# Hybrid trunk kernel: the shift blocks of the first norm go to TensorE, the other modulation blocks leave the output projection, and the norm sums end in PSUM

## The chip, the core and the metric

One core of a Trainium2 chip runs the whole kernel. The metric is the device time in microseconds (us). Three timed runs of the kernel before gave 2037.04, 2032.70 and 2032.36 us, median 2032.7. Short names: PE is TensorE (PEld its weight loads), DVE is VectorE, ACT is ScalarE, POOL is GpSimd, SP is the engine that issues most transfers; an "SPq" or "POOLq" is the queue of that engine.

## The reference

Two layers over 512 tokens (256 of context, 256 latent), width 1024. Cut to what the change touches:

```
mod_l = silu(c)     @ w_ada[l] + b_ada[l]        # 6 x 1024 numbers: shift, scale, gate, twice
mod_c = silu(c_ctx) @ w_ada[l] + b_ada[l]        # the same for the context tokens
rms_norm(x, w) = x * rsqrt(mean(x * x) + EPS) * w
u = modulate(rms_norm(h, norm_w[l, 0]), mod[0], mod[1])     # h * (1 + scale) + shift
z = u @ w_in[l]
y = concat(gated linear recurrence(z), pooling(z)) @ w_out[l]
h = h + mod[2] * y                                          # gated residual
v = modulate(rms_norm(h, norm_w[l, 1]), mod[3], mod[4])
h = h + mod[5] * (swiglu(v) or top-2-of-8 experts(v))
```

Output: the latent tokens after a last norm.

## The kernel before

Features lie on the 128 partitions: h is 8 k-tiles of 128 features x 512 tokens. Every fp32 weight and activation is split in two (w_hi by ACT, w_lo by DVE, 1024 columns at a time, four slots NS), and a product is three matmuls of 512 columns (`mm3`, lines 1239 to 1241). Weights stream by SP in units of 1 MB into two raw slots, each freed when DVE has split it (`lo_done`).

The modulation vectors come in blocks of 128 outputs: 48 a layer, 96 in all. `ada` (line 815) makes one block on DVE: two passes over 128 x 1024 weights (transposed, so outputs lie on partitions), one against silu(c_ctx) and one against silu(c), each with a reduction that adds the bias (line 829). Their order is the list ADA_SEQ. The first 16 (shift and scale of each k-tile of the first norm) are loaded by SP into eight units, the rest one at a time by POOL (`ada_loads`, line 1210) into two halves of one raw slot. Where a block is made is written out by hand: 4 + 2 + 10 in `first` (line 872), one in each of the seven levels of both scans (`fill0`, `fill1`), two in each of the first five of the eight steps of the output projection (line 1042), and the rest in the feed-forward part.

The order of work on every engine is that of the code; semaphores join the engines. At the start PE broadcasts c (line 1260), ACT takes silu, then squares x; POOL adds the squares of the eight k-tiles (`sums`, line 1199), PE sums them over the partitions (`stats`, line 1243: weights are the squares, the moving operand one column), DVE adds EPS and takes the reciprocal, ACT the root, DVE makes a diagonal, PE broadcasts it (`spread`). Then, k-tile by k-tile, DVE makes gain, scaled u32, two modulation blocks, u_lo and a w_lo, and PE does 24 matmuls (8 banks x 3).

After that come the two scans over seven levels (PE: state products of 64 columns, line 1371, and between them a part of a projection), the head norm, and the output projection: two blocks in one pair of banks, then six blocks that alternate between two banks, each waiting for the h step two blocks before (line 1478). The h step is `gated` (line 771).

## Time and profile before

| | |
|---|---|
| profiled execution | 2030.97 us, span 2029.2 us |
| PE busy | 1883.9 us (93%), 9116 matmuls |
| DVE busy | 1596.3 us (79%) |
| ACT busy | 1074.5 us (53%) |
| POOL busy | 88.5 us (4%) |
| matmul lines of `mm3` in the chain that ended last | 20% + 20% + 20% of the span |

The times in the rows are microseconds from the start of the span. An engine's busy time says little where stages differ in what limits them, so the rows below are read stage by stage: who is idle, and what ended the idle time. A matmul of fp32 operands (not of the split type fp32r) stands in the trace as two records. In the first 45 us the column of the granted clock reads 1.00 whatever the records' durations; there the durations are read.

### The profile page before, as it was taken

To read this page: it belongs to the slowest core of one execution; us is meant where nothing else is said; L and a number is where in the kernel's file an instruction comes from. 1 tells how busy PE (TensorE), PEld (TensorE's weight loads), DVE (VectorE), ACT (ScalarE), POOL (GpSimd) and SP (SyncE) were. 2 spreads that over 40 slices of the span, in tenths; PEclk is the share of its full clock that TensorE was granted. 3 is DMA by queue.
4 is the path that set the end of the run, shared out by engine and by line. 5 is a ranking of instruction groups with operands and counts; after the bars stand their busy time and mean duration, and the time that the engine had idled before them with its cause. 6 is when DMAs were issued, how large, how long until landed. Compare 5 with 4: busy or idle time off the path is not lost.

```text
span 2029.2 us, 25993 instructions
## 1 busy us (share of the span) xinstructions
PE 1883.9 (93%) x9116; PEld 1576.2 (78%) x9116; DVE 1596.3 (79%) x1930; ACT 1074.5 (53%) x1237; POOL 88.5 (4%) x119
## 2 busy tenths in 40 slices
PE   3899985799999999997899999999999999999996
PEld 1788874588887877897788888888888888888885
DVE  7885775676777736566698998989989899898996
ACT  3312131322223224124587887878878788787884
POOL 2000001110100010001000000000000000000001
PEclk9999998799999999999799999999999999999998
DMA  6322222265554513115399898988979889898992
GB/s 275 113 104 85 88 104 94 93 211 202 189 189 171 180 63 125 63 68 208 130 375 345 343 364 315 375 341 345 375 303 375 339 347 360 316 370 344 345 366 92
DMA packets 72641, 481.39 MB, mean 237 GB/s; under 512 B 8193, under 2 KB 8449, under 8 KB 19329
## 3 DMA queue, kind: packets, MB, share of 16 engines
q1 hardware_dynamic: 61058, 438.59, 56.5%
q0 software_dynamic: 11520, 41.95, 6.2%
q8 instruction: 40, 0.66, 0.1%
q14 instruction: 23, 0.19, 0.0%
HBM read 479.46 MB, written 1.05 MB: 237 GB/s over the span
## 4 chain that ended last, share of the span: by engine, by line
PE 88%; DVE 6%; issue 3%; POOL 1%; ACT 1%; DMA 1%; SPq 0%; DVEq 0%; POOLq 0%; ACTq 0%
PE bank L1239 20%; PE bank L1241 20%; PE bank L1240 20%; PE bank L1619 5%; PE bank L1620 5%; PE bank L1622 5%; PE bank L1371 4%; PE bank L1561 2%; PE bank L1573 1%; PE bank L1587 1%; POOL arena L1206 1%; DVE spill L829 1%; DVE arena L744 1%; DVE w_lo L735 1%; DVE raw L829 1%
## 5 line engine op out<-in xcount | busy, mean ns | idle before, releaser
L744 DVE TENSOR_TENSOR w_lo<-raw,w_hi 128x1024 fp32r<-128x1024 f32 x452 | 543.7, 1223 | 61.3 <-ACT w_hi L490 40.5
L490 ACT ACTIVATE w_hi<-raw 128x1024 fp32r<-128x1024 f32 x452 | 472.8, 1061 | 99.0 <-PE bank L1241 74.6
L1239 PE MATMUL bank<-w_hi,u_hi 128*128 128x512 f32 x1008 | 403.1, 400 | 2.0 <-DVE u_lo L744 1.5
L1239 PE MATMUL bank<-u_hi,w_hi 128*128 128x512 f32 (+1 forms) x912 | 352.7, 387 | 56.0 <-DVE h L771 26.4
L1241 PE MATMUL bank<-w_hi,u_lo 128*128 128x512 f32 x1008 | 394.1, 391 | 0.0
L1240 PE MATMUL bank<-w_lo,u_hi 128*128 128x512 f32 x1008 | 392.6, 390 | 0.0
L1240 PE MATMUL bank<-u_lo,w_hi 128*128 128x512 f32 (+1 forms) x912 | 348.1, 382 | 0.0
L1241 PE MATMUL bank<-u_hi,w_lo 128*128 128x512 f32 (+1 forms) x912 | 347.7, 381 | 0.0
L744 DVE TENSOR_TENSOR w_lo<-arena,w_hi 128x1024 fp32r<-128x1024 f32 x224 | 272.3, 1224 | 13.8 <-ACT w_hi L490 2.0
L490 ACT ACTIVATE w_hi<-arena 128x1024 fp32r<-128x1024 f32 x224 | 237.6, 1061 | 71.2 <-PE bank L1622 52.2
L477 ACT ACTIVATE w_hi<-raw 128x1024 fp32r<-128x1024 f32 x130 | 136.2, 1055 | 220.0 <-PE bank L1241 194.2
L1239 PEld LDWEIGHTS bank<-u_hi,w_hi 128*128 128x128 f32 x912 | 176.2, 193 | 97.2 <-issue 35.7
L735 DVE TENSOR_TENSOR w_lo<-raw,w_hi 128x1024 fp32r<-128x1024 f32 x130 | 158.4, 1224 | 97.5 <-ACT w_hi L477 97.4
L1241 PEld LDWEIGHTS bank<-w_hi,u_lo 128*128 128x128 f32 x1008 | 189.3, 188 | 40.6
L1239 PEld LDWEIGHTS bank<-w_hi,u_hi 128*128 128x128 f32 x1008 | 189.5, 188 | 38.8 <-issue 1.7
L1240 PEld LDWEIGHTS bank<-w_lo,u_hi 128*128 128x128 f32 x1008 | 189.8, 188 | 37.1
L1241 PEld LDWEIGHTS bank<-u_hi,w_lo 128*128 128x128 f32 x912 | 175.6, 193 | 32.5
L1240 PEld LDWEIGHTS bank<-u_lo,w_hi 128*128 128x128 f32 x912 | 176.0, 193 | 31.3 <-issue 0.2
L1619 PE MATMUL bank<-w_hi,u_hi 128*128 128x512 f32 x448 | 176.2, 393 | 11.9 <-DVE u_lo L744 11.9
L1620 PE MATMUL bank<-w_lo,u_hi 128*128 128x512 f32 x448 | 174.7, 390 | 0.0
L1622 PE MATMUL bank<-w_hi,u_lo 128*128 128x512 f32 x448 | 138.2, 390 | 0.0
L829 DVE CUSTOM_DVE_ANT_0 spill<-raw,vec 128x1024 bf16<-128x1024 f32 x82 | 104.9, 1279 | 26.3 <-DMA raw<-in_ada 26.3
(165 smaller groups left out, 1772.0 us busy)
## 6 DMA issues: line engine op xcount, KB each, us to landing
raw<-in_ms SPq DMA_DIRECT2D x226, 1024.0 KB, 5.6
arena<-in_ms SPq DMA_DIRECT2D x112, 1024.0 KB, 5.8
raw<-in_ws SPq DMA_DIRECT2D x68, 1024.0 KB, 4.8
raw<-in_ada POOLq DMA_DIRECT2D x80, 512.0 KB, 3.8
arena<-in_ada SPq DMA_DIRECT2D x7, 1024.0 KB, 17.2
h<-in_xt SPq DMA_DIRECT2D x2, 1024.0 KB, 10.5
raw<-in_ada SPq DMA_DIRECT2D x1, 1024.0 KB, 25.0
out_lat<-arena SPq DMA_DIRECT2D x2, 512.0 KB, 2.6
```

What stands on the lines that cost most here:

```text
L477: nc.scalar.activation(shaped(w_hi[:, j % NS, :], strided), half_of(raw[:, u % NR, :], half, strided), ACT.Copy).then_inc(hi_done, 1)
L490: nc.scalar.activation(w_hi[:, (S0["moe"] + s) % NS, :], half_of(m_slot(n % NRM), s % 2, 0), ACT.Copy).then_inc(hi_done, 1)
L735: nc.vector.tensor_tensor(shaped(w_lo[:, j % NS, :], strided), half_of(raw[:, u % NR, :], half, strided), shaped(w_hi[:, j % NS, :], strid ...
L744: return nc.vector.tensor_tensor(out, a, b, op)
L829: ins = nc.vector.tensor_tensor_reduce(spent, ada_buf(n), c_b[:, s_, :], 1.0, vec[:, b0:b0 + 1], ALU.mult, ALU.add, mod[:, l, blk, s_:s_ + 1])
L1239: mm(out, lh, rh, start=start, stop=False)
L1240: mm(out, lh, rl, start=False, stop=False)
L1241: return mm(out, ll, rh, start=False, stop=stop)
L1371: ins = mm(SB[2 * (L % 2) + g][:, t * 64:(t + 1) * 64], ks[:, ti * 128:(ti + 1) * 128], seg(qp, ti, 1, m, qh), start=True, stop=True)
L1619: mm(B[6 + nb][:], lh, wh[:, cc], start=first, stop=False)
L1620: mm(B[6 + nb][:], lh, wl[:, cc], start=False, stop=False)
L1622: ins = mm(B[6 + nb][:], ll, wh[:, nb * 512:(nb + 1) * 512], start=False, stop=final)
```

## The change

Three parts. First, the eight shift blocks of the first norm are computed on PE: their weights come untransposed (`ada_p`) in four 1 MB units and are the stationary operand, and silu of the two c vectors, laid on partitions (`c_col`), is the moving operand of two columns; eight k-tiles add up in a bank, DVE adds the bias. Second, the other blocks are placed anew: the eight scale blocks one per k-tile, four behind the loop, two in each of the first two levels of both scans and one in the other five, two beside the state sums of the first scan, none in the output projection; POOL loads them into four slots (two of them in the space that held the squares), and into two from block ADA_WIDE = 25 on. Third, a norm's sum: POOL adds seven squares instead of eight, PE adds the last one in PSUM (in the first norm PE adds all eight and POOL none); EPS is the bias of ACT's root, and DVE's reciprocal follows it. The first x transfers are issued ahead of the modulation weights.

```diff
-ADA_FIRST = 2 * KT
-ADA_SEQ = [(0, w * KT + kt) for kt in range(KT) for w in range(2)]
+V_BADA, V_NORM, V_LB, V_HNW, V_PSC, V_FIN, V_C = 0, 96, 128, 144, 152, 160, 168
+V_ROWS = V_C + 2 * KT
+
+
+ADA_PE = KT
+ADA_FIRST = KT
+ADA_SEQ = [(0, KT + kt) for kt in range(KT)]
 ADA_SEQ += [(0, b) for b in range(2 * KT, ADA_BLKS)] + [(1, b) for b in range(ADA_BLKS)]
 ADA_N = len(ADA_SEQ)
-ADA_GATE1, ADA_MOD2 = 3 * KT, 5 * KT
+ADA_GATE1, ADA_MOD2 = 2 * KT, 4 * KT
+SHIFT_BANK = (7, 5, 4, 3)
+ADA_LVL = [2, 2, 1, 1, 1, 1, 1]
+ADA_WIDE = ADA_FIRST + 4 + sum(ADA_LVL) + 2 + ADA_LVL[0]
...
+def ada_ring():
+
+    slot, load, free, last, uses = [], [], [], {}, {}
+    for n in range(ADA_FIRST, ADA_N):
+        s = (n - ADA_FIRST) % 4 if n < ADA_WIDE else n % 2
+        uses[s] = uses.get(s, 0) + 1
+        slot.append(s)
+        load.append(uses[s])
+        free.append(last.get(s, -1) + 1)
+        last[s] = n
+    return slot, load, free
...
-            load_ada(0)
-            load_ada(1)
+            def load_p(k):
+                sp.dma_start(p_unit[k].rearrange("p b k n -> p (b k n)"), ada_p[k]).then_inc(ada_p_in[k], 16)
+
+            def load_t(k):
+                sp.dma_start(t_unit[k], ada_t[k]).then_inc(ada_t_in[k], 16)
+
             for b in range(2):
                 sp.dma_start(h[:, 4 * b:4 * b + 4, :], xt[:, 4 * b:4 * b + 4, :]).then_inc(x_in[b], 16)
+            load_t(0)
+            load_p(0)
             load(0)
-            load_ada(2)
-            load_ada(3)
+            for k in range(1, KT // 2):
+                load_p(k)
+            load_t(1)
             load(1)
-            for k in range(4, KT):
-                load_ada(k)
+            load_t(2)
+            load_t(3)
...
             def root(n, c0):
-                act.wait_ge(inv_ready, n + 1)
-                nc.scalar.activation(stat[:, c0 // 128:NCH], stat[:, c0 // 128:NCH], ACT.Sqrt).then_inc(rstd_ready, 1)
+                act.wait_ge(mean_sq, n + 1)
+                nc.scalar.activation(stat[:, c0 // 128:NCH], B[6][:, c0 // 128:NCH], ACT.Sqrt,
+                                     bias=eps_t[:]).then_inc(rstd_ready, 1)
 
...
             def stats(n, c0):
 
                 ch = slice(c0 // 128, NCH)
-                dve.wait_ge(mean_sq, n + 1)
-                link(nc.vector.tensor_scalar(stat[:, ch], B[6][:, ch], EPS, None, ALU.add))
-                nc.vector.reciprocal(stat[:, ch], stat[:, ch]).then_inc(inv_ready, 1)
                 dve.wait_ge(rstd_ready, n + 1)
+                link(nc.vector.reciprocal(stat[:, ch], stat[:, ch]))
                 tt(ndiag[:, ch], ident.unsqueeze(1).broadcast_to((128, NCH - c0 // 128, 128)), bc(stat[:, ch], 128),
...
             def first():
 
-                dve.wait_ge(silu_ready, 4)
-                ada(4)
+                def shift(k):
+
+                    dve.wait_ge(shift_mm, k + 1)
+                    tt(mod[:, 0, 2 * k:2 * k + 2, :], B[SHIFT_BANK[k]][:, 0:4].rearrange("p (b s) -> p b s", s=2),
+                       bc(vec[:, V_BADA + 2 * k:V_BADA + 2 * k + 2], 2), ALU.add).then_inc(shift_ready, 1)
+
                 dve.wait_ge(const_in, 16)
                 stats(0, 0)
-                los(1)
-                ada(2)
-                los(1)
+                dve.wait_ge(silu_ready, 5)
+                ada(1)
+                shift(0)
                 dve.wait_ge(rs_ready, 1)
                 for kt in range(KT):
                     gain_of(0, 0, kt, kt + 1)
                     dve.wait_ge(x_in[kt // 4], 16)
                     mod_scaled(0, 0, 0, kt, rs_b)
-                    if kt + 3 < KT:
-                        ada(2)
+                    if kt == 0:
+                        for k in range(1, KT // 2):
+                            shift(k)
+                    if kt + 1 < KT:
+                        ada(1)
+                    dve.wait_ge(shift_ready, kt // 2 + 1)
                     mod_lo(0, 0, 0, kt)
+                    los(1)
+                for _ in range(2):
+                    ada(2)
                     los(1)
...
                     if l == 0:
-                        ada(1)
+                        ada(ADA_LVL[L])
...
-                    if l == 0 and ada_next[0] < ADA_MOD2:
-                        ada(min(2, ADA_MOD2 - ada_next[0]))
...
-            wo_ada = ADA_FIRST + 2 * LEVELS + 2
-            for n, c0 in enumerate((0, 0, 0, CTX, CTX)):
+                    i = n - ADA_FIRST
+                    if n == ADA_FIRST:
+                        pool.wait_ge(shift_ready, KT // 2)
+                        pool.wait_ge(mean_sq, 1)
+                    pool.wait_ge(ada_done, max(ADA_FIRST - 2, ADA_FREE[i]))
+                    pool.dma_start(ada_buf(n), ada_t[n // 2, :, (n % 2) * D:(n % 2 + 1) * D]).then_inc(ada_in[ADA_SLOT[i]], 16)
+
+            for n, c0 in ((1, 0), (2, 0), (3, CTX), (4, CTX)):
                 if n == 1:
-                    ada_loads(ADA_FIRST, wo_ada)
+                    ada_loads(ADA_FIRST, ADA_MOD2 + 2)
                 if n == 2:
                     ada_loads(ADA_MOD2 + 2, ADA_N)
                 for kt in range(1, KT):
-                    sums(n, c0, kt)
-                    if n == 1:
-                        ada_loads(min(wo_ada + 2 * (kt - 1), ADA_MOD2 + 2), min(wo_ada + 2 * kt, ADA_MOD2 + 2))
-                pool.nop().then_inc(sq_summed, 1)
+                    if kt < KT - 1:
+                        sums(n, c0, kt)
...
-                pe.wait_ge(sq_summed, n + 1)
-                for c in range(c0 // 128, NCH):
-                    ins = mm(B[6][:, c:c + 1], sq_sum[:, c * 128:(c + 1) * 128], ones_d[:, 0:1], start=True, stop=True)
-                ins.then_inc(mean_sq, 1)
+                def add(src, start, stop):
+                    for c in range(c0 // 128, NCH):
+                        ins = mm(B[6][:, c:c + 1], src[:, c * 128:(c + 1) * 128], ones_d[:, 0:1],
+                                 start=start and c == c0 // 128, stop=stop, skip_group_check=True)
+                    return ins
+
+                if n == 0:
+                    for kt in range(KT - 1):
+                        pe.wait_ge(sq_ready, kt + 1)
+                        add(sq[:, kt % 2], kt == 0, False).then_inc(sq_used, 1)
+                else:
+                    pe.wait_ge(sq_used, sq_count(n, KT - 1))
+                    add(sq_sum, True, False)
+                pe.wait_ge(sq_ready, KT * (n + 1))
+                add(sq[:, (KT - 1) % 2], False, True).then_inc(mean_sq, 1)
...
-                    pe.wait_ge(silu_ready, 4)
+                    pe.wait_ge(silu_ready, 5)
+                    for k in range(KT // 2):
+                        pe.wait_ge(ada_p_in[k], 16)
+                        for b in range(2):
+                            for kt in range(KT):
+                                ins = mm(B[SHIFT_BANK[k]][:, 2 * b:2 * b + 2], p_unit[k][:, b, kt, :], c_col[:, kt, :],
+                                         start=(kt == 0), stop=(kt == KT - 1))
+                        ins.then_inc(shift_mm, 1)
                     pe.wait_ge(rs_ready, 1)
+                    pe.wait_ge(shift_ready, KT // 2)
```

On PE, at the start of the program (bank is a PSUM bank; arena and raw are buffers in SBUF; x16 is sixteen matmuls), before and after:

```order
L1260 MATMUL bank<-raw,ones 128x512 x4
L1247 MATMUL bank<-ones_d,arena 128x1 x4
L1253 MATMUL bank<-arena,ones 128x512
L1239 MATMUL bank<-u_hi,w_hi 128x512
L1240 MATMUL bank<-u_lo,w_hi 128x512
```

```order
L1320 MATMUL bank<-raw,ones 128x512 x4
L1296 MATMUL bank<-ones_d,arena 128x1 x32
L1313 MATMUL bank<-arena,ones 128x512
L1401 MATMUL bank<-c_col,arena 128x2 x48
L1401 MATMUL bank<-c_col,raw 128x2 x16
L1288 MATMUL bank<-u_hi,w_hi 128x512
L1289 MATMUL bank<-u_lo,w_hi 128x512
```

The one-column matmuls go from 4 to 32, and 64 two-column matmuls now stand ahead of the first projection.

On DVE, the first k-tile of the first norm (ISA is a pass of a modulation block and the read of its sum, mod the modulation vectors), before and after:

```order
L839 SCALAR_TENSOR_TENSOR gain<-mod,vec 128x2
L790 SCALAR_TENSOR_TENSOR arena<-h,gain,arena 128x256 x2
L829 ISA spill,mod<-arena,raw,vec 128x1024
L829 ISA mod 128x1
L829 ISA arena,mod<-arena,raw,vec 128x1024
L829 ISA mod 128x1
L829 ISA spill,mod<-arena,raw,vec 128x1024
L829 ISA mod 128x1
L829 ISA arena,mod<-arena,raw,vec 128x1024
L829 ISA mod 128x1
L799 SCALAR_TENSOR_TENSOR u_lo<-arena,mod,u_hi 128x256 x2
L735 TENSOR_TENSOR w_lo<-raw,w_hi 128x1024
```

```order
L876 SCALAR_TENSOR_TENSOR gain<-mod,vec 128x2
L827 SCALAR_TENSOR_TENSOR arena<-h,gain,arena 128x256 x2
L783 TENSOR_TENSOR mod<-bank,vec 128x4 x3
L866 ISA spill,mod<-arena,raw,vec 128x1024
L866 ISA mod 128x1
L866 ISA arena,mod<-arena,raw,vec 128x1024
L866 ISA mod 128x1
L836 SCALAR_TENSOR_TENSOR u_lo<-arena,mod,u_hi 128x256 x2
L774 TENSOR_TENSOR w_lo<-raw,w_hi 128x1024
```

One modulation block is gone from the k-tile, and three bias additions, each waiting for a group of PE, stand ahead of the one that is left.

On DVE, one step of the output projection and the head of the next, before and after:

```order
L771 SCALAR_TENSOR_TENSOR h<-bank,mod,h 128x256 x2
L829 ISA spill,mod<-raw,vec 128x1024
L829 ISA mod 128x1
L829 ISA raw,mod<-raw,vec 128x1024
L829 ISA mod 128x1
L829 ISA spill,mod<-raw,vec 128x1024
L829 ISA mod 128x1
L829 ISA raw,mod<-raw,vec 128x1024
L829 ISA mod 128x1
L735 TENSOR_TENSOR w_lo<-raw,w_hi 128x1024
L771 SCALAR_TENSOR_TENSOR h<-bank,mod,h 128x256 x2
```

```order
L810 SCALAR_TENSOR_TENSOR h<-bank,mod,h 128x256 x2
L774 TENSOR_TENSOR w_lo<-raw,w_hi 128x1024
L810 SCALAR_TENSOR_TENSOR h<-bank,mod,h 128x256 x2
L774 TENSOR_TENSOR w_lo<-raw,w_hi 128x1024
```

The modulation passes are gone, and h step and w_lo follow each other.

## Rows read from the trace of the kernel before

**Rows 1.** Busy time by stretch: start:end, length, busy (records) per engine, granted clock, DMA share, GB/s
```profile
core 0: us, PE busy (x) PEld busy (x) DVE busy (x) ACT busy (x) POOL busy (x), PEclk, DMA share, GB/s
293.80:305.00 11.20, 11.20 (x50) 9.02 (x48) 5.84 (x10) 2.09 (x4) 0.00 (x0) 1.00 0.00 0
305.00:374.50 69.50, 42.95 (x146) 32.50 (x144) 38.48 (x62) 11.26 (x15) 13.38 (x16) 0.80 0.33 113
```
**Rows 2.** Waits of PE, 300 to 376 us: who for whom, total, times, longest
```profile
PE bank L1239 <- DVE h L771: 26.1, 6, 7.7
```
**Rows 3.** Timeline, output projection: start, duration, what [idle before <- releaser]
```profile
305.73 0.50 PE L1239 MATMUL bank<-u_hi,w_hi 128*128 128x512 f32 x1 [0.36 <-DVE h L771]
...
332.79 1.28 DVE L829 CUSTOM_DVE_ANT_0 spill<-raw,vec 128x1024 bf16<-128x1024 f32 x1 [6.91 <-DMA raw<-in_ada]
...
374.14 0.88 DVE L771 SCALAR_TENSOR_TENSOR h<-bank,mod,h 128x256 f32<-128x256 f32 x2 [4.76 <-PE bank L1241]
```
**Rows 4.** Timeline of the start, ACT and PE
```profile
12.52 1.15 ACT L500 ACTIVATE arena<-h 128x512 f32<-128x512 f32 x2 [2.17 <-DMA h<-in_xt]
...
27.86 1.84 PE L1247 MATMUL bank<-ones_d,arena 128*128 128x1 f32 x8 [18.14 <-POOLq L1226]
31.20 2.08 PE L1253 MATMUL bank<-arena,ones 128*128 128x512 f32 x2 [1.50 <-DVE arena L744]
44.99 0.77 PE L1239 MATMUL bank<-u_hi,w_hi 128*128 128x512 f32 x1 [11.72 <-DVE u_lo L799]
```
**Rows 5.** Waits of PE, 44 to 100 us
```profile
PE bank L1239 <- DVE u_lo L799: 17.7, 4, 11.7
```
**Rows 6.** Timeline of the first FFN norm, ACT and PE
```profile
375.18 0.61 ACT L500 ACTIVATE arena<-h 128x512 f32<-128x512 f32 x1
...
377.75 1.81 PE L1247 MATMUL bank<-ones_d,arena 128*128 128x1 f32 x8 [3.65 <-POOLq L1226]
```
**Rows 7.** Additions on POOL (line 1206): duration ns least/median/most, first and last start
```profile
L1206 POOL TENSOR_TENSOR arena<-arena x30: 722/1290/2125, 16.2 to 2014.1; 128x512 f32<-128x512 f32 x18, 128x256 f32<-128x256 f32 x12
```
**Rows 8.** Timeline of PEld in the scan's output products
```profile
276.69 1.20 PEld L1399 LDWEIGHTS bank<-arena 128*128 128x128 f32 x10
```
**Rows 9.** Weight loads in two stretches of the head norm: length, busy (records), clock, DMA
```profile
285.30:285.50 0.20, 0.20 (x4) 1.00 2.86 328
...
285.70:285.90 0.20, 0.20 (x2) 0.50 0.30 82
```
**Rows 10.** Timeline of DVE, one k-tile of the first norm
```profile
45.90 0.15 DVE L839 SCALAR_TENSOR_TENSOR gain<-mod,vec 128x2 f32<-128x2 f32 x1
...
46.88 1.28 DVE L829 CUSTOM_DVE_ANT_0 spill<-arena,raw,vec 128x1024 bf16<-128x1024 f32 x1
...
51.71 0.88 DVE L799 SCALAR_TENSOR_TENSOR u_lo<-arena,mod,u_hi 128x256 fp32r<-128x256 f32 x2
52.50 1.22 DVE L735 TENSOR_TENSOR w_lo<-raw,w_hi 128x1024 fp32r<-128x1024 f32 x1
53.64 0.15 DVE L839 SCALAR_TENSOR_TENSOR gain<-mod,vec 128x2 f32<-128x2 f32 x1
```
**Rows 11.** Timeline of DVE and PE from the first projection to the scan
```profile
91.04 0.62 DVE L891 CAST msk<-arena 128x896 uint8<-128x896 f32 x1
95.73 1.94 DVE L867 TENSOR_SCALAR arena<-arena,lb 128x512 f32<-128x512 f32 x4 [4.07 <-ACT arena L541]
...
99.16 1.23 DVE L901 TENSOR_SCALAR arena<-arena 128x2048 f32<-128x2048 f32 x1 [0.34 <-ACT arena L548]
100.42 2.29 DVE L744 TENSOR_TENSOR arena<-arena 128x2048 f32<-128x2048 f32 x1
...
103.28 0.94 PE L1359 MATMUL bank<-arena 128*128 128x128 f32 x7
```
**Rows 12.** Timeline of DVE, scan levels 2 and 3
```profile
129.74 2.70 DVE L744 TENSOR_TENSOR arena<-arena 128x1024 f32<-128x1024 f32 x3
...
138.78 2.56 DVE L744 TENSOR_TENSOR arena<-arena 128x1024 f32<-128x1024 f32 x3 [1.58 <-PE bank L1371]
```
**Rows 13.** Chain of waits, PE at scan level 3: start, duration, what
```profile
135.23 3.52 PE bank L1371 x32
```

More of the change, by code:

```diff
@@ L249, in bass_hybrid_trunk @@
         x_in = [sem(f"x_in{i}") for i in range(2)]
-        ada_first_in = [sem(f"ada_first_in{i}") for i in range(KT)]
-        ada_in = [sem(f"ada_in{i}") for i in range(2)]
+        ada_p_in = [sem(f"ada_p_in{i}") for i in range(KT // 2)]
+        ada_t_in = [sem(f"ada_t_in{i}") for i in range(KT // 2)]
+        ada_in = [sem(f"ada_in{i}") for i in range(4)]
+        shift_mm, shift_ready = sem("shift_mm"), sem("shift_ready")
         ada_done = sem("ada_done")
@@ L556, in mixer_proj @@
                 bk = B[2 + hh % 2]
+                if kind == "g" and l == 0:
+                    act.wait_ge(ada_done, ADA_WIDE)
                 if kind == "f0" or kind == "f1":
@@ L633, in mixer @@
                     nc.scalar.activation(sq_o[:, hh, c0:], o_t[:, hh, c0:], ACT.Square).then_inc(osq, 1)
-                act.wait_ge(oinv, l + 1)
-                nc.scalar.activation(stat[:], stat[:], ACT.Sqrt).then_inc(orstd, 1)
+                act.wait_ge(oms, HEADS * l + HEADS)
+                per_head = lambda ap: ap.rearrange("p (h c) -> p h c", h=HEADS)[:, :, c0 // 128:]
+                nc.scalar.activation(per_head(stat[:]), per_head(B[6][:, 0:HEADS * NCH]), ACT.Sqrt,
+                                     bias=eps_t[:]).then_inc(orstd, 1)
                 for hh in range(HEADS):
@@ L846, in _ @@
             nc.vector.memset(ones_hd[:], 1.0 / HD).then_inc(ones_ready, 1)
+            nc.vector.memset(eps_t[:], EPS).then_inc(ones_ready, 1)
             dve.wait_ge(vec_in, 16)
@@ L961, in mixer @@
                 los(1)
+                if l == 0:
+                    ada(1)
                 def states(d):
@@ L1019, in mixer @@
                 sv = stat[:].rearrange("p (h c) -> p h c", h=HEADS)
[L1020 to L1023 removed]
                 dve.wait_ge(orstd, l + 1)
+                link(nc.vector.reciprocal(sv[:, :, ch], sv[:, :, ch]))
                 for hh in range(HEADS):
```

68 lines of the change are left out of this document (36 added, 32 removed).

## The prediction

> **What bounds the kernel now.** I read the busy time by stage first, then the timeline of the stages that the edits touch, then the waits of TensorE (PE). The reader is to see that PE is the bound nearly everywhere, with two exceptions. One is the output projection of layer 0, from 305.0 to 374.5 us: PE is busy 42.95 of 69.5 us there, against all of the 11.2 us ahead of it [rows 1]. The waits name the reason: 26.1 us in six waits of PE for h, which VectorE (DVE) writes [rows 2]. DVE itself sits 6.91 us at a time until a modulation block has landed, because GpSimd (POOL) issues its load only after the sum of squares before it [rows 3]. The other is the start: the first projection matmul begins at 44.99 us [rows 4], and after it PE waits four times for u_lo, 17.7 us, of which 11.72 end at 44.99 and 6.0 come later [rows 4, 5].
>
> The sum is made against the profiled execution, 2030.97 us (span 2029.2 us); the median of the three timed runs is 2032.7, so 1.7 above it.
>
> **Part 1: output projection, modulation out (gain 35.4).** The ten modulation blocks and their ten loads leave this stage. What is left on PE are two blocks in a pair (unchanged) and six blocks of 24 matmuls. The pair's 48 matmuls take 11.1 us of the full-clock stretch [rows 1], 0.23 us each, so a block is 5.5. The first single block starts at 305.73 [rows 3] and needs only the h step of 0.87 ahead of it; six blocks are 33.0, so PE ends at 338.7 and the last h step at 339.6, where it ended at 374.14 + 0.88 = 375.0 [rows 3]. Gain 35.4. What is late next: a block needs w_hi from ScalarE (ACT, about 1), the h step (0.87) and w_lo from DVE (1.14), some 3 us, all inside the 5.5 of the block before, and four slots of split weights lie between; so PE remains the bound.
>
> **Part 2: norm sums.** In every norm the last addition leaves POOL, and PE takes the last square straight from ACT; one addition of EPS leaves the path too, and reciprocal and root change places. At the first FFN norm the last square ends at 375.79, and PE starts at 377.75 after POOL [rows 6]; it could start at 375.95, so 1.8 is gained and 0.2 on DVE. DVE's own w_lo and gain end about 2.7 after the last h step and would cover 0.3 of a larger gain, so I take 2.0. Three more norms have the same chain; POOL's addition has a median of 1.29 and a least of 0.72 [rows 7]. With its hand-over of 0.15 and the 0.2 on DVE that is 1.7, 1.7 and 1.1; the two head norms give 0.2 each. Together 4.9. Each norm adds one more group of eight weight-load pairs, but only the group on the last square stands on the path, as one group did before.
>
> **Part 3: the start (loss 13.0).** Before, ACT is free at 12.52 − 2.17 = 10.35 us and waits for x [rows 4]. Now x is the first large transfer, ahead of two of 1 MB that stood before it, so squares start at 10.4 and PE at 11.1 (if x came no sooner, all below is 2.1 later). PE now does 32 matmuls of one column. The trace shows each fp32 matmul as two records: four make the x8 group of 1.84 us [rows 4], so a pair of weight load and matmul is 0.23 with the last one's drain. I take 0.22 in a long stream: 64 pairs, 14.1 us, mean square at 25.2 (it was 29.70). From there to the end of the broadcast it was 33.28 − 29.70 = 3.58 [rows 4]; less 0.2 it ends at 28.6.
>
> Then come the shift blocks: 8 blocks x 8 k-tiles = 64 matmuls, 128 pairs, in PE's own queue ahead of the first projection. The trace has no matmul of two columns in this kernel. The bounds are the rows of short matmuls: 0.11 at the full clock (ten loads in 1.20) [rows 8] and 0.23 in the slow group [rows 4]. Which one? In the head norm the granted clock fell from 1.00 to 0.50 between 285.5 and 285.7 us, in the middle of an unbroken stream of one-column matmuls, and the loads went from four in 0.2 us to two [rows 9]. So such a stream did not keep 2.4 GHz, and 1.2 GHz is what I take: 128 x 0.22 = 28.2, end at 56.8. At 0.11 it would be 14.1. The last of the four unit loads is not the limit, as they queue among the first eight.
>
> DVE waits for all four shift groups at the first k-tile, before its next modulation block. Behind them stand: the addition of the bias (0.3), one modulation block (four passes of two blocks took 51.71 − 46.88 = 4.83, so 2.41), u_lo 0.79 and w_lo 1.14 [rows 10]. PE starts at 56.8 + 4.6 = 61.4 instead of 45.0: 16.4 later. ACT's part (u_hi) hides under the modulation block.
>
> From there the stage is quicker. A k-tile cost DVE 53.64 − 45.90 = 7.74 with two blocks [rows 10]; with one it is 5.33, below PE's 5.5, so the 6.0 of later waits go. From 44.99 to the first scan matmul at 103.28 [rows 11] PE has eight k-tiles and one more block; less the 6.0 these 58.3 become 52.3, so PE is ready at 113.7. But DVE has more left: w_lo for k-tile 0 ends at 61.3; six k-tiles are 32.0, the last without a block 3.9: 97.2. Four blocks moved behind the loop with two w_lo are 2 x (4.83 + 1.14) = 11.9: 109.1. Mask 0.62, four gates 1.94, w_lo 1.14: 112.7. The two start operations, 1.23 + 2.29, end at 116.3 [rows 11]. PE's scan waits for them, where it did not wait before: 116.3 − 103.3 = 13.0.
>
> **Part 4: the scans (loss 4.0).** Two levels of each scan now carry two blocks instead of one, 2.41 more each. At level 2 DVE is released without idle time (129.74), at level 3 after 1.58 idle [rows 12]: there is no slack at the first levels, though PE's own fill leaves 135.23 − 132.44 = 2.8 between the end of level 2's products on DVE and PE's need for them [rows 12, 13]. Two extra blocks are 4.8, so 2.0 comes through in each scan, once. The bounds are 0 and 4.8. The two blocks placed beside the state sums fall into idle time of DVE.
>
> **Sum.** −35.4 − 2.0 − 4.9 + 13.0 + 4.0 = −25.3: 2005.7 against the profiled execution and 2007.4 against the median. I predict 2006.5.
>
> **Rivals.**
>
> *PE reaches 2.4 GHz in the start.* For it: PE has no gap from 11 to 57 us, and the scans' short matmuls kept a full clock [rows 8]. Against it: the fall at 285.5 [rows 9], and the slow x8 group. The price is 28.2 − 14.1 = 14: about 1992; if the sums are fast as well, some 5 us less. Beside this stands the Trainium skill, "TensorE: Matmul & The Clock Gate", Part 1: the throttled clock is the default and sustained activity of the engine releases it. By that rule this unbroken stream would run fast and the rival's time would hold; the fall inside a busy stream speaks against counting such matmuls as activity.
>
> *Loads and matmuls in turn.* If the two-column matmuls don't overlap the next weight load, a pair costs twice 0.23: 192 pairs x 0.23 = 44 more, 2006.5 + 44 = 2051, slower than before. From 0.22 + 25.3/192 = 0.35 us a pair on, the change loses. For it: each matmul adds to the same bank and two columns hide nothing. Against it: eight loads and eight matmuls in 1.84 [rows 4]. The skill's same page, Part 3, "What overlaps and what doesn't", says that a weight load overlaps a matmul in flight only when their row groups differ, which would make this rival likely; this trace's x8 group, all on full rows, doesn't bear out such a price.
>
> *The output projection finds another bound.* If each of the six blocks waits for ScalarE, h step and w_lo in turn (3 each), up to 18 us of the 35 come back: about 2021. Against: four slots, and DVE without other work there.
>
> *The moved blocks don't hide.* POOL's queue issues their loads in order, now into four slots and at the end two. If a load arrived late at most of the 14 levels by 1 to 2 us, some 22 us would come back: about 2029, no change. For it: two blocks per level need two loads in 9 us. Against: a load waits only for its slot, four blocks back.
>
> **Chances.** Forecast 0.70, full clock 0.15, another bound in the output projection 0.08, in turn 0.04, moved blocks not hidden 0.03. The forecast's own range is 1999 to 2013 (scans 0 to 4.8 each, pairs 0.21 to 0.23, x late by 2.1, the norms' 6.9 from half to whole). For 8 in 10 I go down to the full clock: 1991 to 2016. Under 0.3% (6 us) a run of this kernel is no different from before; faster by more 0.92, within 0.04, slower 0.04.
>
> **What would show it.** Right: the one-column group of 64 records ends near 25 us, the two-column group of 128 near 57, the first projection matmul near 61, the scan's first matmul near 116 after a wait for DVE, six blocks of 5.5 without waits for h, and the last h step some 18 us earlier than before in the whole span. Wrong: 128 pairs in 14 us, or in over 45; waits of PE for w_lo in the output projection; waits of DVE for a load in the scans.

## The result and the profile after

The changed kernel took 2011.3 us (median of four runs, 2009.35 to 2013.47), the kernel before 2034.6 beside it (2032.36 to 2037.04): ratio 0.9887, 95% interval 0.9871 to 0.9902, so 23.2 us faster. Timed again beside two experiments it took 2008.0 against 2032.3, ratio 0.9882 (0.9866 to 0.9899). Its profiled execution took 2013.47 (span 2011.7) and was the longest of its four, that of before (2030.97) was shorter than any of its four timed ones, so the two traces differ by only 17.5 us of span. All differences of traces below add up to 17.5, not to 23.2.

The output projection by stretch (start:end, length, busy (records) of each engine, granted clock, DMA share, GB/s), which answers to [rows 1]:

```profile
318.60:329.80 11.20, 10.87 (x48) 8.65 (x47) 5.86 (x10) 2.60 (x4) 0.00 (x0) 1.00 0.00 0
329.80:363.70 33.90, 33.74 (x152) 28.00 (x152) 14.52 (x21) 11.00 (x15) 10.17 (x6) 1.00 0.26 92
```

PE is busy 33.74 of 33.9 us, at full clock. The wait of PE for h from 300 to 376 us (who for whom, total, times, longest), against 26.1 us in [rows 2]; PE's other waits in that window belong to the norms on either side:

```profile
PE bank L1288 <- DVE h L810: 0.4, 1, 0.4
```

The timeline of DVE there, last two h steps (start, duration, what, [idle before <- releaser]), against [rows 3]: one every 5.45 us, DVE idle 3.05 of them for PE, no modulation block between.

```profile
357.37 0.88 DVE L810 SCALAR_TENSOR_TENSOR h<-bank,mod,h 128x256 f32<-128x256 f32 x2 [3.04 <-PE bank L1290]
358.55 1.23 DVE L774 TENSOR_TENSOR w_lo<-raw,w_hi 128x1024 fp32r<-128x1024 f32 x1 [0.30 <-ACT w_hi L508]
362.82 0.88 DVE L810 SCALAR_TENSOR_TENSOR h<-bank,mod,h 128x256 f32<-128x256 f32 x2 [3.05 <-PE bank L1290]
```

The start on PE, against [rows 4]. Sums of one column, broadcast, shifts of two columns, and the first projection matmul, which waits for DVE's w_lo behind the shifts:

```profile
11.05 13.79 PE L1296 MATMUL bank<-ones_d,arena 128*128 128x1 f32 x64 [1.29 <-ACT arena L531]
26.23 2.07 PE L1313 MATMUL bank<-arena,ones 128*128 128x512 f32 x2 [1.40 <-DVE arena L783]
28.10 20.48 PE L1401 MATMUL bank<-c_col,arena 128*128 128x2 f32 x96
48.44 6.97 PE L1401 MATMUL bank<-c_col,raw 128*128 128x2 f32 x32
60.20 0.77 PE L1288 MATMUL bank<-u_hi,w_hi 128*128 128x512 f32 x1 [4.79 <-DVE w_lo L774]
```

The scans on PE: its first matmul, the products of level 0 and of level 3 of the first scan, and the head norm's sums behind both. [Rows 11] have the first at 103.28, [rows 13] the third with 3.52.

```profile
115.07 5.44 PE L1428 MATMUL bank<-arena 128*128 128x128 f32 x32 [3.94 <-DVE arena L783]
...
121.29 3.79 PE L1440 MATMUL bank<-arena 128*128 128x64 f32 x32 [0.78 <-DVE arena L783]
...
150.63 5.34 PE L1440 MATMUL bank<-arena 128*128 128x64 f32 x32 [1.53 <-DVE arena L783]
...
305.57 6.40 PE L1534 MATMUL bank<-ones_hd,arena 128*128 128x1 f32 x32 [1.53 <-ACT arena L670]
```

Within level 3 the granted clock goes to 0.50 (1.2 GHz) and stays there until 159.4, though PE is busy throughout. PE by microsecond (length, busy (records), granted clock, DMA):

```profile
152.00:153.00 1.00, 1.00 (x10) 0.79 0.00 0
153.00:154.00 1.00, 1.00 (x6) 0.50 0.00 0
...
159.00:160.00 1.00, 1.00 (x5) 0.79 0.00 0
160.00:161.00 1.00, 1.00 (x6) 1.00 0.81 123
```

The first FFN norm, against [rows 6]: PE starts on the last square 0.06 us behind ACT, with a full clock; h ends at 363.70 and the first FFN matmul begins at 371.81.

```profile
363.86 0.61 ACT L531 ACTIVATE arena<-h 128x512 f32<-128x512 f32 x1
364.53 1.05 PE L1296 MATMUL bank<-ones_d,arena 128*128 128x1 f32 x8 [0.96 <-ACT arena L531]
371.81 0.76 PE L1288 MATMUL bank<-u_hi,w_hi 128*128 128x512 f32 x1 [3.42 <-DVE u_lo L836]
```

Where the time went, by the times of the same events in both traces:

| stretch | before | after | difference |
|---|---|---|---|
| to the scan's first matmul | 103.28 | 115.07 | +11.8 |
| from there to level 0's products | 4.52 | 6.22 | +1.7 |
| from level 0 to the head norm's sums | 175.16 | 184.28 | +9.1 |
| head norm's sums to first single block | 22.77 | 24.26 | +1.5 |
| first single block to last h step's end | 69.29 | 33.87 | −35.4 |
| to the first FFN matmul | 11.53 | 8.11 | −3.4 |
| from there to the end | 1642.65 | 1639.89 | −2.8 |
| sum | | | −17.5 |

The 35.4 us were not waits alone. Before, PE was busy for 42.95 of 69.5 us at a granted clock of 0.80 [rows 1], here for 33.7 at 1.00 with the same six blocks: about 26 us of waits went, and 9 of slow matmuls with them.

### The profile page after: what moved, and what is told of

Read it like the earlier page. It is cut to its first block, busy times and chain, and to the rows that moved or that the text cites. A ratio compares the mean times of both kernels' runs of the same rounds, so it can differ in the third digit from the quotient of the medians.

```text
span 2011.7 us, 26366 instructions
## 1 busy us (share of the span) xinstructions
PE 1923.7 (96%) x9324; PEld 1620.1 (81%) x9324; DVE 1569.5 (78%) x1896; ACT 1075.0 (53%) x1238; POOL 72.9 (4%) x108
## 3 DMA queue, kind: packets, MB, share of 16 engines
HBM read 479.47 MB, written 1.05 MB: 239 GB/s over the span
## 4 chain that ended last, share of the span: by engine, by line
PE 89%; DVE 8%; issue 2%; ACT 1%; DMA 0%; POOL 0%; DVEq 0%; ACTq 0%; POOLq 0%
PE bank L1288 20%; PE bank L1290 20%; PE bank L1289 20%; PE bank L1688 5%; PE bank L1689 5%; PE bank L1691 5%; PE bank L1440 3%; DVE arena L783 2%; PE bank L1630 2%; PE bank L1642 1%; PE bank L1401 1%; PE bank L1656 1%; DVE w_lo L774 1%; DVE spill L866 1%; PE bank L1296 1%
## 5 line engine op out<-in xcount | busy, mean ns | idle before, releaser
L783 DVE TENSOR_TENSOR w_lo<-raw,w_hi 128x1024 fp32r<-128x1024 f32 x452 | 543.6, 1223 | 61.1 <-ACT w_hi L521 40.2
L1290 PEld LDWEIGHTS bank<-u_hi,w_lo 128*128 128x128 f32 x912 | 174.6, 191 | 31.8
L783 DVE TENSOR_TENSOR arena<-arena 128x1024 f32<-128x1024 f32 (+7 forms) x100 | 81.2, 859 | 51.5 <-PE bank L1440 51.0
```

The lines of the kernel that those rows point to most:

```text
L783: return nc.vector.tensor_tensor(out, a, b, op)
L1290: return mm(out, ll, rh, start=False, stop=stop)
```

## The experiments

The gain below the kernel before, timed in the same job, is given for each; the changed kernel's is 23.2 and 24.3. The interval of a ratio reaches some 3 us to either side.

**What of the 35.4 was the order on GpSimd?** The kernel before with one edit:

```diff
                 for kt in range(1, KT):
-                    sums(n, c0, kt)
                     if n == 1:
                         ada_loads(min(wo_ada + 2 * (kt - 1), ADA_MOD2 + 2), min(wo_ada + 2 * kt, ADA_MOD2 + 2))
+                    sums(n, c0, kt)
```

> The kernel before, with one edit: in the first FFN norm's loop on GpSimd the two loads of modulation blocks are issued ahead of the addition of squares instead of behind it. All ten blocks stay in the output projection on DVE. It asks what of the 35.4 us there was GpSimd's order. Theory A (DVE sat 6.91 us at a time for a block whose load GpSimd issued only behind the sum that waited for the h step, so the loop ran in turn): the loads go out one addition and one h step earlier, about 4.4 us less in each of five steps: 2013, 20 to 22 below 2034.8. Rival B (DVE's own work of two blocks a step and the slot that a load needs set the pace): 5 us or less gained, 2030 or more.

Measured: 2005.3 us, ratio 0.9859 (0.9843 to 0.9875), 29.4 below. This one exchange of two statements gains more than the whole change. Between the profiles of the two it is 25.8 (span 2003.4 instead of 2029.2), as the profiled execution of before was a short one. Its output projection on DVE:

```profile
312.01 1.22 DVE L735 TENSOR_TENSOR w_lo<-raw,w_hi 128x1024 fp32r<-128x1024 f32 x1
313.15 0.87 DVE L771 SCALAR_TENSOR_TENSOR h<-bank,mod,h 128x256 f32<-128x256 f32 x2
...
315.14 2.31 DVE L829 CUSTOM_DVE_ANT_0 raw<-raw,vec 128x1024 f32<-128x1024 f32 x1
...
320.93 0.86 DVE L771 SCALAR_TENSOR_TENSOR h<-bank,mod,h 128x256 f32<-128x256 f32 x2
...
350.96 0.88 DVE L771 SCALAR_TENSOR_TENSOR h<-bank,mod,h 128x256 f32<-128x256 f32 x2 [2.45 <-PE bank L1241]
```

DVE no longer idles for a load: an h step comes every 7.78 us, the length of its own work with two blocks, where PE needs 5.4, and PE's waits for h are down from 26.1 to 7.9. From the first single block (307.33) to the last h step's end (351.84) it takes 44.5 us, against 69.3 before and 33.9 after. So 24.8 of the 35.4 were the order of GpSimd's queue, and 10.6 DVE's work with two blocks a step. Theory A holds, and its estimate was too low. One pass took 2.31 us instead of 1.28: a GpSimd addition begins at 314.83 beside the pass that begins at 315.14, and the same pairing returns in each of the five steps with blocks but the first.

**The norms.** The changed kernel with GpSimd adding all eight squares again in the four later norms:

```diff
...
-                    pe.wait_ge(sq_used, sq_count(n, KT - 1))
-                    add(sq_sum, True, False)
+                    pe.wait_ge(sq_used, sq_count(n, KT))
+                    add(sq_sum, True, True).then_inc(mean_sq, 1)
+                    return
...
```

> The changed kernel, but in the four norms behind the first one GpSimd adds all eight squares and PE sums only its result, as the kernel before did; the EPS and root order stay as in the changed kernel. Theory A (the last addition of GpSimd and its hand-over stand on the path of each of these norms): the four norms give back 1.8 + 1.7 + 1.7 + 1.1, so 5 to 7 us: 2017. Rival B (something else ends last there, DVE's gain or w_lo): under 1.5 us in all, 2012.

Measured: 2013.7, ratio 0.9903 (0.9887 to 0.9920), 20.9 below, so 2.3 to 3.4 us slower than the changed kernel. By the medians that lies between the two theories, but they mix two stages. In its profile no fall of the clock lies between level 0 and the head norm, which took 179.4 us and not 184.3 (the falls are taken up below), while 1.6 us more than in the changed kernel's second profile went ahead of level 0. The norms lie behind the last h step. From its end to the end of the span it took 1652.1 us, the changed kernel in its second profile 1645.7 (the last h step of this kernel, then of that one; spans 2009.4 and 2006.2):

```profile
356.39 0.88 DVE L810 SCALAR_TENSOR_TENSOR h<-bank,mod,h 128x256 f32<-128x256 f32 x2 [3.04 <-PE bank L1289]
...
359.61 0.88 DVE L810 SCALAR_TENSOR_TENSOR h<-bank,mod,h 128x256 f32<-128x256 f32 x2 [3.05 <-PE bank L1290]
```

That is 6.4 us, inside theory A's 5 to 7. Of the nine experiments below with the new norms seven took 1645.6 to 1645.8 there, one 1644.8 and one 1649.1, and the changed kernel's first profile 1648.0: 3.0 is the least that two profiles give, and 6.3 to 6.5 what most give. In its first FFN norm PE waits for GpSimd as it did before:

```profile
359.95 1.87 PE L1295 MATMUL bank<-ones_d,arena 128*128 128x1 f32 x8 [3.61 <-POOL arena L1254]
```

From its first single block (323.41) to the first FFN matmul (368.67) it takes 45.26, against 41.98 in the changed kernel's profile and 42.64 in its second one: 2.6 to 3.3 are in this norm.

**What the shifts on PE cost.** Only the first of eight k-tiles of each shift block is computed (7/8 of each shift sum are left out):

```diff
-                            for kt in range(KT):
+                            for kt in range(1):
...
-                                         start=(kt == 0), stop=(kt == KT - 1))
+                                         start=True, stop=True)
```

> The changed kernel with the shift matmuls of the first of eight k-tiles only (seven eighths of that sum are left out), so 16 weight-load pairs instead of 128. My theory: the loss at the start is the stream of pairs at 0.213 us each, and all behind it waits for its end. 112 pairs fewer are 23.9 us: the first projection at 36.3 instead of 60.2, the whole at about 1987 to 1988 (2011.3 less 23.9). Rival: the loss is the wait for the units of weights, and the stage would wait for transfers that land up to 35 us: then less than 10 us come back, 2002 or more.

Measured: 1985.2, ratio 0.9750 (0.9734 to 0.9767), 49.6 below. The shifts took 2.56 + 0.99 us instead of 27.3, and the first projection matmul began at 36.25 instead of 60.20. The whole price of 112 pairs comes through to the end.

**Does a wider stream raise the clock?** 64 columns per shift matmul, of which one of each half is read:

```diff
...
-                                ins = mm(B[SHIFT_BANK[k]][:, 2 * b:2 * b + 2], p_unit[k][:, b, kt, :], c_col[:, kt, :],
+                                ins = mm(B[SHIFT_BANK[k]][:, 64 * b:64 * b + 64].rearrange("p (s r) -> p s r", s=2),
+                                         p_unit[k][:, b, kt, :], c_col[:, kt, :].unsqueeze(2).broadcast_to((128, 2, 32)),
```

> The changed kernel with 64 columns in each shift matmul instead of two (each of the two c columns repeated 32 times, the same result). Theory A: the granted clock follows how many columns PE streams, and a matmul of 64 columns hides under its weight load; the pairs go from 0.213 to about 0.11 after a slow beginning, 10 to 13 us less, about 2000. Theory B: the clock follows only whether PE has instructions, or the load alone sets the pair: no change, 2011. Theory C: more columns cost time, as a matmul and the next load take turns: 128 pairs longer by 0.05 to 0.1, 2018 to 2024.

Measured: 2006.8, ratio 0.9863 (0.9846 to 0.9879), 28.0 below. The shifts took as long as with two columns:

```profile
27.88 20.58 PE L1401 MATMUL bank<-c_col,arena 128*128 128x64 f32 x96
48.25 7.03 PE L1401 MATMUL bank<-c_col,raw 128*128 128x64 f32 x32
```

So neither the clock rose nor did the columns cost anything. Its gain of some 4 us lies behind: from level 0 (122.45) to the head norm (301.83) it took 179.4 us, not 184.3, as no fall of the clock came there. One came ahead of it: from the scan's first matmul to level 0 it took 7.5 us, the changed kernel 6.2 and, in its second profile, 4.6. PE from 120 to 282 us, this kernel:

```profile
120.00:282.00 162.00, 154.67 (x969) 1.00 0.28 97
```

and the changed kernel:

```profile
120.00:282.00 162.00, 154.67 (x939) 0.97 0.27 94
```

The same, with the first norm's sums at 64 columns too:

```diff
...
-                        ins = mm(B[6][:, c:c + 1], src[:, c * 128:(c + 1) * 128], ones_d[:, 0:1],
+                        w = 64 if n == 0 else 1
+                        ins = mm(B[6][:, c * w:(c + 1) * w], src[:, c * 128:(c + 1) * 128], ones_d[:, 0:w],
...
```

> As e2_wide, and the first norm's one-column sums on PE have 64 columns too. Theory A: the clock is at its upper level before the shifts begin; the sums end 4 to 6 us sooner, the broadcast is 1 us shorter, all shift pairs are 0.11: 16 to 20 us less than the changed kernel, about 1993. Theory B: no change, 2011. If ScalarE's squares limit the sums (0.63 and a hand-over per k-tile), 3 us less come from them.

Measured: median 2008.9, ratio 0.9879 (0.9859 to 0.9899), but its four runs were 1996.9, 2005.9, 2011.8 and 2013.3. The profiled one is the first, and in it the shifts ran at about twice the rate:

```profile
28.12 11.67 PE L1403 MATMUL bank<-c_col,arena 128*128 128x64 f32 x96
39.63 3.74 PE L1403 MATMUL bank<-c_col,raw 128*128 128x64 f32 x32
48.16 0.77 PE L1289 MATMUL bank<-u_hi,w_hi 128*128 128x512 f32 x1 [4.79 <-DVE w_lo L775]
```

That is 15.2 us for 128 pairs, 0.12 each on average. The first nine or so still follow each other every 0.21, the others every 0.11, so the price of the rival with the full clock (0.11 a pair) was right, and its condition can be met. But PE then waits 4.79 us for DVE, and the clock falls:

```profile
43.40:48.00 4.60, 0.00 (x0) 0.88 0.00 0
...
50.00:53.00 3.00, 3.00 (x9) 0.50 0.00 0
```

What the other three runs did was not profiled. Here the Trainium skill, "TensorE: Matmul & The Clock Gate", Part 1, holds in one half: the throttled clock is the default and activity releases it. PE starts at 1.2 GHz in every kernel profiled here (a pair of the first norm's sums takes 0.22 to 0.23 us) and reaches 2.4 later. In the changed kernel 128 pairs of two columns kept PE without a gap for 27.3 us and released nothing in that time.

**The wait behind the shifts.** DVE's addition of shifts 2 to 4 is moved from ahead of the first k-tile's modulation block to behind its w_lo:

```diff
                     mod_scaled(0, 0, 0, kt, rs_b)
-                    if kt == 0:
-                        for k in range(1, KT // 2):
-                            shift(k)
                     if kt + 1 < KT:
                         ada(1)
...
                     los(1)
+                    if kt == 0:
+                        for k in range(1, KT // 2):
+                            shift(k)
```

> The changed kernel with VectorE's waits for the last three shift groups moved behind the first k-tile's modulation block, u_lo and w_lo, so these 4.3 us lie under PE's shifts. My theory: PE starts the projection 4.3 us sooner and VectorE's row of work, which the first scan waits for, moves by as much: 2007. Rival: what VectorE has behind the loop sets the scan's start whatever the first k-tile does: no change, 2011.

Measured: 2005.0, ratio 0.9854 (0.9838 to 0.9870), 29.8 below. PE waits for DVE no more, and starts 4.7 us earlier; the remaining 1 or 2 us are within the spread that falls make.

```profile
55.49 0.77 PE L1288 MATMUL bank<-u_hi,w_hi 128*128 128x512 f32 x1 [0.30 <-issue]
```

**All three together,** with DVE's wait moved as well: the shifts with 128 columns, the sums with 64, and two extra matmuls of 256 columns (results unused) where PE is idle. The extra matmuls in the code:

```diff
...
+            def busy():
+                mm(B[6][:, 0:256].rearrange("p (a b) -> p a b", a=2), ones[:], ones_d[:].unsqueeze(1).broadcast_to((128, 2, 128)),
+                   start=True, stop=True, skip_group_check=True)
+            busy()
...
                 mm(B[b][:], ones[0:1, :], c_row[:, 512 * b:512 * (b + 1)], start=True, stop=True).then_inc(c_mm, 1)
+            busy()
```

> The changed kernel with three edits that ask what opens PE's clock at the start and whether it stays open: the shift matmuls stream 128 columns instead of 2 and the first norm's sums 64 instead of 1 (same results, only column 0 is read), two extra matmuls of 256 columns with all 128 rows are put ahead of the sums, where PE has nothing to do, and DVE waits for shifts 2 to 4 only behind the first k-tile's w_lo, so that PE does not wait 4.8 us behind the shifts. In the kernel with 64 columns in both places one profiled run had its 128 shift pairs in 15.4 us instead of 27.5, but the clock fell again behind the 4.8 us wait, and its four times lay between 1996.9 and 2013.3. Theory A (wide streams open the clock, the wait behind them closed it): shifts in 15 to 16 us or less, first projection matmul near 44 with 0.23 us a matmul from its start, 1990 to 1994, and a spread under 5 us. Rival B (whether the clock opens is a matter of chance, not of columns): times spread over 10 us again, median near 2000. Rival C (128 columns cost stream time, as they need 256 column passes a pair): shifts of 27 us or more, 2005 or above.

Measured: 1995.2 (1992.8 to 1997.8), ratio 0.9811 (0.9795 to 0.9828), 39.4 below. Its shifts took 11.46 + 3.73 us. PE waits for nobody behind them, and the clock doesn't fall: the projection's matmuls follow each other at the pace of 2.4 GHz, and the granted clock reads 1.00 from 43.4 to 55 us. The median is 1 us above A's range, and a spread of 5.1 against the 16.4 of the kernel without the moved wait and the extra matmuls speaks for A.

```profile
39.47 3.73 PE L1409 MATMUL bank<-c_col,raw 128*128 128x128 f32 x32
43.50 0.47 PE L1289 MATMUL bank<-u_hi,w_hi 128*128 128x512 f32 x1 [0.30 <-issue]
43.81 0.39 PE L1290 MATMUL bank<-u_lo,w_hi 128*128 128x512 f32 x1
```

The extra matmuls alone, with the changed kernel's narrow streams and the moved wait:

> The changed kernel with DVE's moved wait and the two extra matmuls of 256 columns, but with its own narrow streams (2 columns a shift matmul, 1 a sum). It asks which of the edits opened PE's clock in the kernel that took 1995. Theory A (the width of the streams did): shift pairs at 0.213, 27.5 us in all, and the time of the kernel with only the moved wait, 29.8 us below before, 2003 to 2005. Rival B (the two extra matmuls did): pairs at 0.12, 15.4 us, 39 below before, 1993 to 1996.

Measured: 2006.4, ratio 0.9865 (0.9849 to 0.9882), 26.0 below. The shifts took 27.3 us again, so the extra matmuls open nothing by themselves, nor did 64 columns in the shifts alone. All three profiles in which the shifts ran at 0.12 (the kernel with wide sums, all three edits together, and the last kernel below) are of kernels whose sums stream 64 columns ahead of them. Whether that width does it alone, and in every run, is not shown: the kernel that had it without the extra matmuls spread over 16.4 us. Of the 3.8 us that this kernel gains less than the one with the moved wait alone, 3.2 lie behind the start: level 0 to the head norm took 185.8 us, with two falls of the clock, there 182.6 with one.

```profile
28.06 20.48 PE L1407 MATMUL bank<-c_col,arena 128*128 128x2 f32 x96
```

**The scans.** The table of blocks per level:

```diff
-ADA_LVL = [2, 2, 1, 1, 1, 1, 1]
+ADA_LVL = [1, 1, 1, 2, 2, 1, 1]
```

> The changed kernel, but the two levels of a scan that carry two modulation blocks are the fourth and fifth instead of the first and second (the table reads 1, 1, 1, 2, 2, 1, 1). Nothing else moves. Theory A (DVE, with one block more at each of the first two levels, is late at levels 2 and 3 of both scans, and PE waits 0.78 and 1.53 us there twice, 4.6 us in all): these waits shrink or go, since the later levels had more room on DVE, and the time is 2007 (4 us below 2011.3), down to 2004 if a fall of the granted clock behind such a wait goes too. Rival B (PE only waits elsewhere for the same DVE work): 2011, the same 4.6 us of waits one or two levels later. Rival C (later levels are as tight): over 2013.

Measured: 2002.2, ratio 0.9842 (0.9826 to 0.9858), 32.5 below, more than A said. PE's waits for DVE at the levels (L1440), from 110 to 270 us, are those of a scan with one block a level; in the changed kernel they were 4.8 us in five, the longest 1.5:

```profile
PE bank L1440 <- DVE arena L783: 1.6, 2, 0.8
```

From level 0 (119.69) to the head norm (296.36) it takes 176.7 us, with one fall, at 185.7. The kernel before with its loads exchanged has one block a level, took 176.7 there too, and had one fall as well, at 174.6; without a fall the kernel before took 175.2. So at the fourth and fifth level the added blocks cost nothing that shows.

The changed kernel once more:

> The changed kernel unedited, timed beside the two below. The time on record is 2011.3 with an interval of some 3 us, and three of its variants (64 columns in the shifts, DVE's wait moved, two-block levels moved) came out 2 to 5 us lower than their own terms explain. Theory A (2011.3 holds, the variants really avoid falls of PE's granted clock that this kernel has): 2010 to 2013 again, profile with falls in scan 1. Rival B (the falls land elsewhere in other executions): median below 2009, falls elsewhere in the profile.

Measured: 2008.0, as given above. Its profile has falls at 150.6 and 191.5 us, behind the same two waits as the first profile's, none at the scan's first matmuls, and again 184.3 us from level 0 to the head norm. So rival B's other places did not show, though its median did, and theory A's falls are there.

Six blocks back into the output projection, one behind each of the first six h steps, with the next load ahead of GpSimd's addition; one block at every level, two fewer at the start:

```diff
-ADA_LVL = [2, 2, 1, 1, 1, 1, 1]
+ADA_LVL = [1, 1, 1, 1, 1, 1, 1]
...
-                for _ in range(2):
-                    ada(2)
-                    los(1)
+                ada(2)
+                los(2)
...
                     gated(FFN[l], l, 2, kt, B[kt % 2][:], c0)
+                    if l == 0 and ada_next[0] < ADA_MOD2:
+                        ada(1)
                     los(1)
...
                 for kt in range(1, KT):
+                    if n == 1 and kt < KT - 1:
+                        ada_loads(wo + 1 + kt, wo + 2 + kt)
```

> The changed kernel with six modulation blocks put back into the output projection, one behind each of the first six h steps, with GpSimd's load of the next block ahead of its addition of squares; in return each level of a scan has one block (not two at the first two), and two blocks, not four, stand behind the first projection's loop. Theory A (an output projection step has 5.5 us of PE and room on DVE for 0.87 + 2.41 + 1.22 = 4.5; the extra blocks at the levels cost 4.6 us of waits and clock falls behind them, the two behind the loop 4 us of PE's wait for the scan's start): output projection as before at 5.5 a block, 4.8 us less waits in the scans, 3.9 less at the start, 2002 to 2003, or 1998 if the falls go too. Rival B (DVE's blocks in the output projection slow it by DVE and GpSimd at the same memory, a pass taking 2.3 instead of 1.28): six times 1 us back and more, 2008 or above.

Measured: 1998.3 (1993.5 to 2001.8), ratio 0.9827 (0.9805 to 0.9850), 34.0 below, 10 better than the changed kernel. From its first projection matmul (60.19) to level 0 (116.31) it takes 56.1 instead of 61.1 (59.5 in the second profile), and 178.2 instead of 184.3 from there to the head norm (294.46). The output projection and norm, from its first single block (317.13) to the first FFN matmul (360.12), take 43.0, where the changed kernel has 42.0 and 42.6: six blocks for at most 1 us.

**The version that beats both** has all of it: this placement, the wide streams, the extra matmuls and the moved wait.

> The one above with the wide shift and sum streams, the two extra matmuls and DVE's moved wait of the kernel that took 1995.2. Theory A (the gains add, as they lie in different stages: start 16, scans 4.8, scan start 4.0): 1995.2 - 8.8 = 1986, a spread below 5 us. Rival B (with the shifts done at 43 us the start is DVE's, and what it has left behind the loop sets the scan's start in both): 1990 or above.

Measured: 1982.9 (1978.3 to 1984.0), ratio 0.9748 (0.9730 to 0.9765), 49.3 below the kernel before and 25 below the changed one. The gains add, and a little more. DVE in its output projection has an h step every 5.37 us with a block in each and no idle time named, and still keeps up with PE's six blocks (PE waits 0.4 us for h there):

```profile
310.69 0.87 DVE L811 SCALAR_TENSOR_TENSOR h<-bank,mod,h 128x256 f32<-128x256 f32 x2
...
316.06 0.86 DVE L811 SCALAR_TENSOR_TENSOR h<-bank,mod,h 128x256 f32<-128x256 f32 x2
```

## Why the prediction was right, and where its steps were off

The median of 2011.3 lies in the forecast's own range and 4.8 above its value; the sum said −25.3, the two traces −17.5, the medians −23.2. The changed kernel's second profile (span 2006.2) lies 23.0 below before's. In it the scans cost 9.3 instead of 4.0, the start 11.6 instead of 13.0, and the norms gave 8.4 instead of 6.9: that the total came so close is in part luck, as misses of opposite sign stand in it.

*Part 1, −35.4:* measured −35.4, with PE at 5.5 a block and no wait but the first. The prediction had named the load that GpSimd issued behind its addition, but had not priced it alone: it was 24.8 of the 35.4, to be had without moving a block.

*Part 2, −2.0 and −4.9:* the first FFN norm gave 3.4. Beside the 1.8 on PE the sums and the broadcast ran at full clock for part of their time, 1.05 and 1.45 us instead of 1.81 and 2.08. From the first FFN matmul to the end came 2.8, where 4.7 of the 4.9 were to come; in the second profile it was 2.7 and 5.7. Together that is 6.2 and 8.4, against 6.7. In the first profile the clock fell in the second FFN norm's sums, which took 2.77 us and not 1.92. Undoing the additions cost 6.4 behind the last h step, where these terms make 6.3; the 2.3 to 3.4 of the medians hid it, as the scans of that kernel ran without a fall. So this part was right in size.

*Part 3, +13.0:* measured +11.8, and each mark within 1.5: mean square at 24.84 (25.2), broadcast 28.30 (28.6), shifts 55.41 (56.8), first projection 60.20 (61.4), scan 115.07 (116.3). A pair took 0.213, not 0.22, and that is the whole difference, 192 × 0.007 = 1.3. The choice of 1.2 GHz was right.

*Part 4, +4.0:* this is the step that failed: the clock behind the scans' waits was put at nothing. The delay by the blocks themselves was right: three kernels with the same two-block levels and no fall of the clock between level 0 and the head norm (shifts of 64 columns, old norm sums, and wide streams with moved wait) all take 179.4 us there, the kernel before 175.2, so the blocks cost 4.2. But the changed kernel took 184.3 in both of its profiles (as did the one with the shortened shifts), in which the clock was at 1.2 GHz for 10.2 us in two falls, which is 4.9 more, and before it, at the scan's first matmuls, 1.7 more in one of them. In the kernel before, the granted clock was 1.00 from 120 to 282 us. With the head norm at the slow clock (1.5) the scans' part is 12.3 instead of 4.0 in the profiled run, and the last h step ended 11.3 us earlier than before, not the 18 that the prediction named as a sign. A wait of PE was counted at its own length, and what PE did in the microseconds behind it was left at full speed.

That the falls come of the waits that the blocks add is not shown. From level 0 to the head norm each fall in any profile began 2.5 to 4.2 us behind the beginning of a wait of PE, and with the waits of levels 2 and 3 gone the stretch took 176.7. But some of these waits were short (0.8 ahead of the fall at 216 us in the kernel with the blocks put back, and of one at 214 with the wide sums), and there was no fall in this stretch in the three kernels that have the same waits as the changed one. And the changed kernel's second fall stands behind a wait of 2.4 us that the kernel before has too (2.3): there the clock stayed up, and with nothing but the loads exchanged, which left the scans as they were, it fell. PE just ahead of that fall and in it, in that kernel:

```profile
172.00:174.00 2.00, 0.17 (x2) 1.00 0.04 6
175.00:177.00 2.00, 2.00 (x8) 0.50 0.69 174
```

What decides it stays open.

The rivals: *full clock in the start* had the right price a pair, 0.11, and its condition was not met by two columns, nor by 64 in the shifts alone. *In turn* is out, as 0.213 a pair also holds for 64 columns. *Another bound in the output projection* and *moved blocks not hidden* left nothing in the waits.

## What to carry to other kernels

Before work is moved off an engine, ask what its idle time waits for: a load queued behind an unrelated wait on GpSimd was 24.8 of 35.4 us, and mended by exchanging two statements. Then spread side work by room per step: a step in which PE has 5.4 us of work and DVE, with a block, no more than that takes the block for at most 0.2 (six for 1 us); the first two scan levels, without slack, took four at 4.2 us, about 1 each, and the fourth and fifth took them for nothing that shows. A short wait of PE in a stage near the bound is to be priced as a range, with the slow clock that may follow: the blocks' 4.2 us came with 4.9 of slow matmuls in three profiles and with none in three others.

## What the runs showed of the hardware

Pairs of a weight load of 128 columns and a matmul of 1, 2 or 64 columns, fp32, follow each other every 0.21 us at 1.2 GHz, and with 64 and 128 columns every 0.11 to 0.12 once the clock is at 2.4. The Trainium skill, "TensorE: Matmul & The Clock Gate", Part 3, says that a weight load overlaps a matmul in flight only when their row groups differ. All these pairs are on full rows, and a stream 32 times as wide (27.3 us for 128 pairs with 2 columns, 27.4 with 64) did not lengthen a pair. In turn, 62 more columns would have added some 6.6 us, an estimate from the 0.43 us that 512 columns take at this clock. So here the measurement decides against it.

The granted clock of the changed kernel's profile reads 1.00 in the first 60 us too, where PE runs at 1.2 GHz: the first projection's matmuls follow each other every 0.43 us at 60.8 and every 0.23 from 64 on. Until the clock has risen once, only the records' spacing tells it.

A DVE pass of a modulation block takes 1.28 us, and 2.31 where a GpSimd addition runs beside most of it. In the profiles of the kernel before (5 passes) and of the one with the loads exchanged (9), every slow pass overlaps an addition, and none without one is slow; why is not shown.
